# Attention of a two-layer trunk step: a pair's value strips split over its two units, the fifth key block's strips and the row-sum strips set at the second unit

### Which function is being tuned?

```python
N_Q_HEADS = 8; N_KV_HEADS = 2; HEAD_DIM = 64; BLOCK = 128; DEPTH = 2
def block_attention(q, k, v):
    ...
    def one_block(qi):
        s = jnp.einsum('bqhgd,bkhd->bhgqk', qi, k, preferred_element_type=jnp.float32) * scale
        p = jax.nn.softmax(s, axis=-1).astype(v.dtype)
        return jnp.einsum('bhgqk,bkhd->bqhgd', p, v)
    o = lax.map(one_block, qb)
```

### Which lines change?

The strips of a pair are now set by two functions. For the late latent pairs (4 to 15) the strips of key blocks 0 to 3 stay behind the transposes of the next pair's first unit, and those of key block 4 go between the scores and the transposes of its second unit. The row-sum strips of every pair but the last go behind the transposes of the second unit. For pairs 0 to 3 and the prompt's (16 to 19) the value strips stay where they were.

```diff
-                def values(v):
-
-                    tt = v // 4
-                    w(pe, pt_a, l, 2 * v + 2)
-                    if v >= 2:
-                        w(pe, at_v, l, v - 1)
-                    if 2 * v in MOD_TURNS:
-                        pe.wait_ge(mod_ev, MODT * l + 4 + 4 * MOD_TURNS[2 * v])
-                    nk = 5 if tt < NS else 1
-                    for c in range(nk):
+                def chunks_of(v):
+
+                    return 5 if v // 4 < NS else 1
+
+                def values(v, c0, c1):
+
+                    tt, nk = v // 4, chunks_of(v)
+                    if c0 == 0:
+                        w(pe, pt_a, l, 2 * v + 2)
+                        if v >= 2:
+                            w(pe, at_v, l, v - 1)
+                        if 2 * v in MOD_TURNS:
+                            pe.wait_ge(mod_ev, MODT * l + 4 + 4 * MOD_TURNS[2 * v])
+                    for c in range(c0, c1):
...
-                    i.then_inc(pv_p.sem, 1)
+                    if c1 == nk:
+                        i.then_inc(pv_p.sem, 1)
+
+                def spread_sums(v):
+
                     w(pe, rc_v, l, v + 1)
                     for a in range(2):
                         sums = recip[:, 2 * v + a:2 * v + a + 1].broadcast_to([P, DH])
...
                 for u in range(NU):
                     if u + 2 < NU:
                         score(u + 2)
+                    v = u // 2 - 1
+                    late = HQ // 2 <= v < NS * HQ // 2
+                    if late and u % 2 == 1:
+                        values(v, 4, chunks_of(v))
                     turn_probs(u)
-                    if u >= 2 and u % 2 == 0:
-                        values(u // 2 - 1)
+                    if v >= 0 and u % 2 == 0:
+                        values(v, 0, 4 if late else chunks_of(v))
+                    if v >= 0 and u % 2 == 1:
+                        spread_sums(v)
                     if u == NS * HQ + 1:
                         w(pe, hr_g, l, hr_g.per)
                         gate_ret(0)
...
-                values(NU // 2 - 1)
+                values(NU // 2 - 1, 0, chunks_of(NU // 2 - 1))
+                spread_sums(NU // 2 - 1)
```

### What does the profiler show before the change?

One profiled execution on the slowest core, in us unless ns is written; L12 is line 12 of the kernel. 1 busy time (PEld: TensorE's weight loads), 2 busy tenths in 40 slices (PEclk: granted clock), 3 DMA queues, 4 the chain that ended last, 5 costly groups with the idle time before them and its releaser, 6 DMA issues.

```text
span 2291.9 us, 26956 instructions
## 1 busy us (share of the span) xinstructions
PE 2073.8 (90%) x11039; PEld 1627.3 (71%) x11039; DVE 1302.8 (57%) x1768; ACT 812.6 (35%) x1034; POOL 260.8 (11%) x212
## 2 busy tenths in 40 slices
PE   4999899999999969999659999999999995999991
PEld 1687555699995458888537765648999854788881
DVE  1487345444433468888466843553353244888893
ACT  2225521100001147788432364121000011688871
POOL 2133010200000100000111401010000000100102
PEclk7999999999999869999879999999999995899996
DMA  9125620312214479999531254021312313799984
GB/s 362 59 78 201 260 45 1 111 37 95 108 38 184 137 295 404 411 410 405 233 140 54 96 221 148 10 74 37 111 38 105 143 47 147 303 414 410 415 337 156
DMA packets 95101, 417.16 MB, mean 182 GB/s; under 512 B 7496, under 2 KB 9592, under 8 KB 64128
## 3 DMA queue, kind: packets, MB, share of 16 engines
q1 hardware_dynamic: 70656, 329.27, 37.2%
q0 software_dynamic: 19536, 68.25, 7.9%
q10 hardware_dynamic: 4784, 17.87, 1.9%
HBM read 378.85 MB, written 36.50 MB: 181 GB/s over the span
## 4 chain that ended last, share of the span: by engine, by line
PE 85%; DVE 8%; DMA 3%; ACT 2%; issue 1%; POOL 0%; ACTq 0%; DVEq 0%; POOLq 0%
PE ps L691 76%; PE ps L832 2%; PE ps L703 2%; DMA ring_lo<-in_w_in_dram 2%; PE ps L1131 1%; ACT work L1377 1%; PE ps L1142 1%; DVE work L1668 1%; DVE k_low L1688 1%; DVE q_stacked L1683 1%; DMA work<-y_dram,slots_u 1%; DVE work L2082 1%; DVE work L2084 1%; DVE work L2085 1%; PE ps L897 1%
## 5 line engine op out<-in xcount | busy, mean ns | idle before, releaser
L2039 DVE TENSOR_TENSOR expert_low<-ring_lo,expert_high 128x2048 fp32r<-128x2048 f32 x172 | 386.3, 2285 | 3.4 <-ACT expert_high L1493 3.4
L1493 ACT ACTIVATE expert_high<-ring_lo 128x2048 fp32r<-128x2048 f32 x172 | 326.3, 1914 | 108.6 <-PE ps L691 92.0
L691 PE MATMUL ps<-ring_lo,hT 128*128 128x512 f32 (+1 forms) x800 | 322.8, 560 | 23.2 <-ACT hT L1298 12.7
L691 PEld LDWEIGHTS ps<-ring_lo,hT 128*128 128x128 f32 x800 | 151.9, 194 | 172.6 <-issue 167.7
L691 PE MATMUL ps<-expert_high,x_high 128*128 128x512 f32 x512 | 208.3, 407 | 9.6 <-DVE expert_low L2039 9.6
L691 PE MATMUL ps<-expert_high,x_low 128*128 128x512 f32 x512 | 202.6, 396 | 0.0
L691 PE MATMUL ps<-expert_low,x_high 128*128 128x512 f32 x512 | 201.3, 393 | 0.0
L1442 ACT ACTIVATE work<-ps 128x640 f32<-128x640 f32 x48 | 33.8, 705 | 448.8 <-PE ps L691 448.8
L691 PE MATMUL ps<-h_hi,w_hi 128*128 128x320 f32 x768 | 175.1, 309 | 2.7 <-POOL h_lo L2208 2.7
L691 PE MATMUL ps<-h_lo,w_hi 128*128 128x320 f32 x768 | 175.0, 309 | 0.0
L691 PE MATMUL ps<-h_hi,slot_rounded 128*128 128x320 f32 x768 | 174.9, 309 | 0.0
(11 more groups left out here) (286 smaller groups left out, 3595.0 us busy)
## 6 DMA issues: line engine op xcount, KB each, us to landing
ring_lo<-in_w_up_dram SPq DMA_DIRECT2D x64, 1024.0 KB, 8.1
ring_lo<-in_w_gate_dram SPq DMA_DIRECT2D x54, 1024.0 KB, 7.8
ring_lo<-in_w_down_dram SPq DMA_DIRECT2D x54, 1024.0 KB, 8.3
ring_lo<-in_w_in_dram SPq DMA_DIRECT2D x26, 2048.0 KB, 8.5
ring_lo<-in_w_mod_dram SPq DMA_DIRECT2D x24, 2048.0 KB, 11.6
y_dram<-branch ACTq DMA_DIRECT2D x32, 512.0 KB, 8.0
work<-in_w_down_dram SPq DMA_DIRECT2D x10, 1024.0 KB, 7.6
work<-in_w_gate_dram SPq DMA_DIRECT2D x10, 1024.0 KB, 8.4
```

The source lines that it names most:

```text
L691: return pe.matmul(out, lhsT, rhs, start=(k == 0), stop=(k == n - 1))
L1493: A(e_high[n % HIGH], e_raw[n % RAW], ACT.Copy).then_inc(ec_a.sem, 1)
L2039: TT(out=e_low[n % RAW], in0=e_raw[n % RAW], in1=e_high[n % HIGH].bitcast(F32), op=ALU.subtract).then_inc(el_v.sem, 1)
```

### What were the times without the change?

| what | value |
|---|---|
| time, median of 3 runs | 2298.46 us (2293.59 to 2300.02) |
| the profiled execution: its time / its span | 2293.72 us / 2291.9 us |
| TensorE (PE) matmul busy | 2073.8 us, 90% of the span |
| VectorE (DVE) busy | 1302.8 us, 57% |
| ScalarE (ACT) busy | 812.6 us, 35% |
| mean granted TensorE clock | 0.948 of full speed |
| transposes of the probabilities and others at L832 | 336 instructions, median 273 ns |
| stretch 198 to 330 us (first layer's attention and after) | PE busy 121.73 us of 132, DVE 53.97, ACT 61.32, clock 1.00 |

### What did the forecast say?

It took the in-order handover among TensorE, ScalarE and VectorE as the bound: late pairs, a 4.38 us loop (4.4 to 4.5 with handovers), stay near 4.41, other pairs lose slightly; 1 us more on 2298 gives 2299 us, range 2292 to 2307.

### What happened to the run time?

New time over old: 1.006, so slower.

| | before | after |
|---|---|---|
| time, median (lowest to highest) | 2293.86 us (2292.83 to 2300.02) | 2308.12 us (2305.36 to 2309.70) |
| ratio to the kernel before | 1 | 1.006, 95% interval 1.005 to 1.007 |
| the profiled execution: its time / span | 2293.72 / 2291.9 us | 2307.14 / 2305.3 us |

What follows compares the result with a forecast made beforehand.

Steps and rivals of the forecast that it cites:

- The step that the prediction had right: Late latent pairs: row-sum strips, 0.25 us, fill TensorE's 0.53 us idle; about 0.22 us a pair gained if nothing else closed.
- another loop: Late pairs, VectorE: the row-sum copy delays the second unit's maximum, so the slack returns as a wait of ScalarE.
- the fifth strips at no cost: Late pairs, TensorE: the fifth block's strips only move inside its busy time; no time was given to them.
- the loop of the late pairs: Strips, copy, maximum, exponential, transposes, strips: 4.38 us, with handovers 4.4 to 4.5; late pairs within 0.1 us of 4.41.
- The second step that failed: Early pairs and the prompt's pairs, whose sums also move: may lose 0.1 to 0.2 us each; no clock term.
- the way to a slower end: Late maximum holds up the first unit's exponential and next scores: 0.3 us over 40 pairs, 12 us; slower end's chance 0.17.

### Why was the prediction wrong?

The change put a pair's row-sum strips behind the second unit's transposes, and the fifth key block's value strips of the late pairs (4 to 15 of the 16 latent pairs) between that unit's scores and its transposes. The forecast was 1 us more; it cost 14 us, 2308.12 for 2293.86 us.

**The main cause.** VectorE works its list in order, and its copy of the row sums stands ahead of the second unit's next maximum. Strips set later make the copy late, and the maximum with it, and the exponential behind that. In the prompt's pairs, whose units have 128 keys instead of 640, there is no other work to hide this: ScalarE waits 0.95 us for the maximum twice, TensorE 0.53 and 0.91 us for ScalarE, and the granted clock of TensorE then falls from 1.00 to 0.50, for 7 us in the first layer and 3.5 in the second. With TensorE's list kept as changed and only the maximum taken ahead of the copy on VectorE, these waits and this fall are gone, and the kernel takes 2300.49 us, beside 2296.78 us for the kernel before in the same series: a ratio of 1.0011 (1.0000 to 1.0022) instead of 1.006, about 11 of the 14 us. By the traces the same swap makes attention and what follows it 4.7 and 3.7 us shorter in the two layers, 8.4 of 14.5 us; of what stays the latent pairs have 2.5 us, and a second fall of the clock, told of below, nearly all the rest.

**The step that the prediction had right.** It said that the strips fill TensorE's idle 0.53 us ahead of the first unit's transposes, that this would be worth 0.22 us a pair if nothing else closed, and that VectorE's copy, which already waited for the strips, would close another loop. All three are in the traces: that idle is gone, the row-sum strips moved without the split gave late pairs of 4.27 us for 4.41, and the exponential waits 1.06 us for the maximum. In the late pairs that other loop is worth 0.08 us: 4.65 us with the copy first, 4.57 with the maximum first.

**The first step that failed: the fifth strips at no cost.** The prediction let them only move inside TensorE's busy time, and left them out of the loop of the late pairs. It summed that loop by way of ScalarE's copy of the first unit's probabilities, 4.38 us (its terms add to 4.40), with handovers 4.4 to 4.5. The loop measured 4.64, by another branch: the late exponential holds the second unit's next scores (0.93 us from one to the other), behind them come the fifth strips and only then the transposes.

**They have a cost of their own.** At each passage between loads of 128x128 and of 128x64 in the latent pairs TensorE's loads stand idle 0.16 to 0.19 us, whether a semaphore is waited for (the sums) or not (the fifth strips). Strips behind strips of the same shape have none. The kernel before has two such passages a pair, the changed one six. By itself this fills the old idle and more: with the maximum taken first, so that VectorE holds up nothing, late pairs still took 4.57 us; with the fifth strips and the sums side by side ahead of the transposes, four passages and the old wait back, 4.71 us. The split costs 0.38 us a late pair (4.65 against 4.27 with the value strips whole). The Trainium skill, TensorEngine Tiling (Array Packing), section Key Properties, says that changing the tiling mode, not just the tile, drains TensorE; the traces agree, with 0.16 to 0.19 us a change.

**The second step that failed, and the larger: the prompt's pairs, and the clock, which had no term.** The prediction gave the prompt's pairs and the early ones (0 to 3) 0.1 to 0.2 us each. Early pairs lost 0.07 us each, with the maximum first too (4.63 for 4.56), so not by VectorE's order. But the prompt's four pairs lost 2.26 us in the first layer, where the clock fell inside them, and 1.58 in the second, and the fall of the clock cost another 1.92 and 1.65 behind them. The prediction did name a late maximum as the way to a slower end, at 2310 us and 0.3 us a pair over all 40; it gave it too small a chance, and looked for it evenly over the pairs.

**Is it the idle that brings the clock down?** With spare matmuls in the prompt's idle stretches, and the order as changed, the clock stayed at 1.00 there in both layers. It fell in both layers wherever that idle was left (the changed kernel, and the prompt's pairs moved alone), and in none where it wasn't: the kernel before, whose waits there are 0.46 and 0.37 us, the latent pairs moved alone, the maximum taken first, and the two kernels that changed the late pairs' lists alone. This rests on one trace of two layers for each kernel. The Trainium skill, TensorE: Matmul & The Clock Gate, section HAM oscillation — how this bites in real kernels, tells of a kernel in which TensorE waits for transfers between short pieces of work, and each next piece starts at the lower clock. The rows at 0.50 here are of that kind, but behind waits of 0.53 and 0.91 us, shorter than those of the page's kernel.

**What stays open.** A second fall of the clock, some 25 us later at the state products (runs of 16 matmuls that follow attention), costs about 1.5 us where it comes. In the traces it came in no layer of the kernel before and in both of the changed one, in both with the latent pairs moved alone and with the maximum first, in none with the prompt's pairs moved alone, and in one of two with the row-sum strips moved but the value strips whole, with the fifth strips and the sums side by side, and with the spare matmuls. With the latent pairs moved alone it came behind idle that the kernel before has too (busy 2.04 us of 4, clock 1.00). What decides it these runs don't show. Nor do the times of the halves add up neatly: moved alone, the latent pairs and the prompt's each measured 1.0015, some 7 us together of 14, though the traces give 7.0 and 8.8 us. Outside the two long stretches all the kernels do the same work, and there their traces differ as much, from 1970.3 to 1977.8 us, so one trace or a few microseconds of the time don't settle this. And that filling the idle gives the clock's loss back in time was not shown, since the spare matmuls (1.98 us for two, into 0.91) were longer than the idle: 2308.72 us.

### What carries over to other kernels?

Moving work into one engine's idle time also moves its result. Look at what the consumer's list has behind it: where a later, urgent item stands behind the consumer in an in-order list, swap those two first. Count the changes of load shape in TensorE's list before splitting a group of narrow matmuls: strips that stood together for free cost 0.3 to 0.4 us a late pair here once set apart. And cost a change at the smallest tiles of a loop, not only at its common ones: the prompt's few small units had about as much loss as all the large ones, and a fall of the clock on top.

### What did the runs show of the hardware?

- A change between 128x128 and 128x64 fp32 loads in the latent pairs cost TensorE 0.16 to 0.19 us of idle loads each time, with or without a semaphore.
- Behind 4 us in which TensorE was busy 2.47 us the granted clock fell to 0.50, for 7 us in one layer and 3.5 in the other; the 16 matmuls of one state product took 3.78 us for 2.05. A fall of 3.5 us cost 1.5 to 1.7 us, the one of 7 us about 2.6 (1.92, and the 0.68 us by which the prompt's pairs took longer than in the other layer).
- Behind like idle at the state products (2.04 us busy of 4) the clock fell in some traces and held at 1.00 in others.
- A 128x512 fp32 matmul with fp32 operands took 0.99 us as a spare (1.98 for two, 1.12 for one alone), so it is a coarse filler for idle under a microsecond.
